# The last tile's embedding in two column halves, and the other tile's last residual on ScalarE and GpSimd

**Profiler page.** The page is one execution under the profiler, slowest core; times in us unless marked ns, Lnnn a source line. Parts: engine busy times, 40 slices in busy tenths (PEclk is TensorE's granted clock), DMA queues, the critical chain, the costliest instruction groups (busy, mean ns, idle before and its releaser), DMA issues.

```text
span 2074.5 us, 30465 instructions; the slowest of 8 cores (2070.4 to 2074.5 us)
## 1 busy us (share of the span) xinstructions
PE 2006.8 (97%) x10566; PEld 1028.8 (50%) x10744; DVE 1125.2 (54%) x1801; ACT 837.3 (40%) x1338; POOL 81.5 (4%) x154
## 2 busy tenths in 40 slices
PE   5999999999999999999999999999999999999996
PEld 3566656666555444444444444444444444444442
DVE  2667574313875848421576666741177575753137
ACT  4463164213656317321474613531166540742125
POOL 0000000000000000000000000000000000000000
PEclk9999999999999999999999999999999999999998
DMA  8436335444433633645486433444344434345342
GB/s 191 79 62 132 62 62 90 84 72 79 95 62 62 124 70 63 101 72 92 95 201 161 99 73 74 82 72 82 61 102 72 71 83 81 62 72 102 62 71 82
DMA packets 37236, 182.09 MB, mean 88 GB/s; under 512 B 3424, under 2 KB 6624, under 8 KB 19168
## 3 DMA queue, kind: packets, MB, share of 16 engines
q0 software_dynamic: 22624, 147.87, 40.9%
q1 hardware_dynamic: 13920, 31.17, 4.6%
q10 hardware_dynamic: 544, 1.08, 0.2%
HBM read 311.19 MB, written 12.58 MB: 156 GB/s over the span
## 4 chain that ended last, share of the span: by engine, by line
PE 89%; DVE 4%; issue 3%; ACT 3%; DMA 1%; DVEq 0%; ACTq 0%; SPq 0%
PE PS L358 69%; PE PS L375 10%; PE PS L442 5%; PE PS L395 1%; PE PS L483 1%; ACT U1A L669 1%; PE PS L451 1%; DVE XA L1263 1%; DMA XA<-xT 1%; PE PS L469 1%; ACT U1B L669 1%; PE PS L401 0%; DVE XB L1255 0%; DVE U1B L1230 0%; ACT TMP L796 0%
## 5 line engine op out<-in xcount | busy, mean ns | idle before, releaser
L358 PE MATMUL PS<-U0A,WB 128*128 128x512 bf16 (+2 forms) x2268 | 398.8, 333 | 4.1 <-ACT U56A L738 1.7
L358 PE MATMUL PS<-U0B,WB 128*128 128x512 bf16 x1755 | 392.3, 379 | 1.9
L358 PEld LDWEIGHTS PS<-U0A,WB 128*128 128x128 bf16 x2304 | 223.9, 98 | 166.0 <-issue 3.4
L358 PEld LDWEIGHTS PS<-U0B,WB 128*128 128x128 bf16 x1792 | 174.0, 98 | 203.5
L783 ACT ACTIVATE TMP<-PS 128x512 f32<-128x512 f32 (+1 forms) x256 | 150.7, 598 | 238.5 <-PE PS L358 213.1
L669 ACT ACTIVATE U1A<-PS 128x512 f32<-128x512 f32 (+1 forms) x64 | 37.2, 600 | 423.4 <-PE PS L375 216.8
L1519 POOL DMA_DIRECT2D WB<-wst x138 | 73.5, 533 | 1860.3 <-PE PS L358 1272.6
L358 PE MATMUL PS<-U3A,WB 128*128 128x512 bf16 (+1 forms) x634 | 117.9, 337 | 0.3
L358 PE MATMUL PS<-U3B,WB 128*128 128x512 bf16 x502 | 116.3, 379 | 0.5
L1230 DVE TENSOR_TENSOR U1A<-U1A 128x512 bf16<-128x512 f32 (+3 forms) x64 | 44.2, 690 | 98.1 <-ACT U1A L669 98.1
L358 PE MATMUL PS<-U2A,WB 128*128 128x512 bf16 (+1 forms) x474 | 91.3, 337 | 0.3
(11 more groups left out here) (204 smaller groups left out, 2768.2 us busy)
## 6 DMA issues: line engine op xcount, KB each, us to landing
WB<-wst POOLq DMA_DIRECT2D x132, 1024.0 KB, 9.2
wfold<-WB SPq DMA_DIRECT2D x4, 1024.0 KB, 4.9
outT<-XA SPq DMA_DIRECT2D x16, 256.0 KB, 4.4
outT<-XB SPq DMA_DIRECT2D x16, 256.0 KB, 5.7
WB<-wfold POOLq DMA_DIRECT2D x4, 1024.0 KB, 5.2
WB<-wst POOLq DMA_DIRECT2D x6, 512.0 KB, 5.6
XB<-xT SPq DMA_DIRECT2D x4, 512.0 KB, 13.2
U2A<-wsT SPq DMA_DIRECT2D x4, 512.0 KB, 6.4
```

Of the source, the lines that this page charges most:

```text
L358: m = e.matmul(PS[:, bk, 0:w], WB[:, b, k * kstride + fi * 128: k * kstride + (fi + 1) * 128], rhs(k, c0, c0 + w), start=(k == 0), stop=(k ...
```

**Old kernel.**

| | before |
|---|---|
| time, median of 3 runs | 2077.94 us (2076.75 to 2078.1) |
| profiled execution: its own time | 2076.34 us |
| its span (slowest core; all cores 2070.4 to 2074.5) | 2074.5 us |
| TensorE matmul busy | 2006.8 us, 97% of the span |
| VectorE / ScalarE / GpSimd busy | 1125.2 us (54%) / 837.3 us (40%) / 81.5 us (4%) |
| from 2034.40 to 2055.70 us: TensorE / VectorE / ScalarE busy | 20.36 / 14.97 / 14.04 us of 21.30 |
| from 2055.70 to 2075.00 us: TensorE / VectorE / ScalarE busy | 1.13 / 11.24 / 4.86 us of 19.30 |

**Task.**

```python
def rmsnorm(x, g):
    xf = x.astype(jnp.float32)
    y = xf * lax.rsqrt(jnp.mean(xf * xf, axis=-1, keepdims=True) + EPS)
    return (y * g.astype(jnp.float32)).astype(x.dtype)
...
    for i in range(DEPTH):                     # DEPTH = 2, D_MODEL = 1024, SEQ = 4096, BATCH = 4
        h = rmsnorm(x, pre_mix_g[i])
        proj = h @ w_in[i] + b_in[i]                                  # (B, S, 5120)
        ...
        x = x + rmsnorm(merged @ w_o[i], post_mix_g[i])
        h = rmsnorm(x, pre_ffn_g[i])
        f = jnp.square(jax.nn.relu(h @ w_ff1[i])) @ w_ff2[i]          # 1024 -> 4096 -> 1024
        x = x + rmsnorm(f, post_ffn_g[i])
        # ---- gated per-layer input embedding ----
        gate = jax.nn.sigmoid(x @ w_ple_gate[i])
        e = p[i] @ w_ple_proj[i]                                      # 256 -> 1024
        x = x + rmsnorm(gate * e, post_ple_g[i])
    return x
```

**Modification.** Of tile B in the last pass, the whole embedding (gate, projection, sigmoid, product, squares, sum, reciprocal root, residual, store) is done for columns 0 to 255 and then for columns 256 to 511, by instructions of half the width. The sum of squares of the first half is put into the second half's matmuls, after the eighth of them. Of tile A in the last pass, the residual moves off VectorE: ScalarE multiplies the 8 chunks by the norm's gain (`gain`), GpSimd multiplies them by the reciprocal root and adds them to the residual. In the last pass the orders of ScalarE and VectorE are new, and ScalarE loads two function tables more (`sigmoid_table` between the halves, `ln_table` ahead of the last two squares).

```diff
+
+        self.halves = [(OWN0, OWN0 + TT // 2), (OWN0 + TT // 2, COLS)] if p == NPASS - 1 and s == B else [self.r]
 
 
...
@@ -492,10 +502,14 @@
 
                 def ends(i):
                     return (aG[s](p, i),)
-                side("G", mG, s, p, 0, block(p, GATE0), xb, ready, ends, g.cbs, between)
-                for oc in range(4):
-                    proj(oc)
-                rows("G", mG, s, p, 4, block(p, GATE1), xb, ready, ends, g.cbs, after=proj)
+                for half, (a, b) in enumerate(g.halves):
+                    if half:
+                        def between():
+                            sums(s, p, PLE)
+                    side("G", mG, s, p, 8 * half, block(p, GATE0), xb, ready, ends, blocks(a, b), between)
+                    for oc in range(4):
+                        proj(8 * half + oc)
+                    rows("G", mG, s, p, 8 * half + 4, block(p, GATE1), xb, ready, ends, blocks(a, b), after=proj)
 
             q.wait_ge(*dInit(0, 0))
...
@@ -628,13 +642,13 @@
                 if p + 1 < NPASS:
                     sums(A, p + 1, PRE)
                     mask_totals(p + 1)
-            sums(B, NPASS - 1, PLE)
+            sums(B, NPASS - 1, PLE, 1)
...
@@ -783,18 +799,31 @@
                     e.activation(out=view(TMP[:, n % 3, 0:g.n], g.cbs), in_=ps(("F1", s, p, i), g.cbs),
                                  func=AF.Relu).then_inc(aR[s].hit(p, i), 1)
 
+            def gain(p, *every):
+
+                for dc in every:
+                    y = S[A].f(PLE_O, dc, *SPAN[p][A].r)
+                    q.wait_ge(*dE[A](p, dc))
+                    e.activation(out=y, in_=y, func=AF.Identity, scale=cv(SPAN[p][A].l, V_POSTPLE, dc)).then_inc(aY.hit(p, dc), 1)
+
+            def ln_table():
+                e.activation(out=EPSD[:], in_=EPSC[:], func=AF.Ln)
...
@@ -974,6 +1003,8 @@
                 x_copy(B, p, 7)
                 gate(A, p, 7)
                 squares(A, p, PLE, 6, 7)
+                if p + 1 == NPASS:
+                    gain(p, 0, 1)
                 rsqrt(A, p, PLE)
                 sigmoid_table()
                 if p + 1 < NPASS:
...
@@ -993,17 +1024,31 @@
                     rs_exp(A, p + 1, PRE)
                     squares(B, p, PLE, 6, 7)
                 else:
-                    gate(B, p, 0, 1, 2, 3)
+                    gate(B, p, 0, 1, 2, 3, 4)
                     squares(B, p, PLE, 0, 1, 2)
-                    gate(B, p, 4)
+                    gain(p, 2)
+                    gate(B, p, 5)
                     squares(B, p, PLE, 3)
-                    gate(B, p, 5)
-                    squares(B, p, PLE, 4)
+                    gain(p, 3)
                     gate(B, p, 6)
-                    squares(B, p, PLE, 5)
+                    squares(B, p, PLE, 4, 5)
+                    gain(p, 4)
                     gate(B, p, 7)
                     squares(B, p, PLE, 6, 7)
-                rsqrt(B, p, PLE)
+                    gain(p, 5, 6)
+                    rsqrt(B, p, PLE)
+                    sigmoid_table()
+                    gate(B, p, 8, 9, 10, 11, 12)
+                    squares(B, p, PLE, 8, 9, 10)
+                    gain(p, 7)
+                    gate(B, p, 13)
+                    squares(B, p, PLE, 11)
+                    gate(B, p, 14)
+                    squares(B, p, PLE, 12, 13)
+                    gate(B, p, 15)
+                    ln_table()
+                    squares(B, p, PLE, 14, 15)
+                rsqrt(B, p, PLE, 0 if p + 1 < NPASS else 1)
 
...
@@ -1229,20 +1274,21 @@
                             q.wait_ge(*dSq[s](p, dsq(j, dc - 1)))
                     e.tensor_tensor(out=out, in0=s0, in1=t, op=ALU.add).then_inc(dSq[s].hit(p, dsq(j, dc)), 1)
 
-            def mul(s, p, j, d0):
+            def mul(s, p, j, d0, h=0):
 
                 g, T = SPAN[p][s], S[s]
+                a, b = g.halves[h] if j == PLE else g.r
                 if j == PLE:
-                    q.wait_ge(*dE[s](p, d0 + 1))
-                    q.wait_ge(*aRs[s](p, 7))
+                    q.wait_ge(*dE[s](p, 8 * h + d0 + 1))
+                    q.wait_ge(*aRs[s](p, 7 + 2 * h))
                 else:
                     n = (0 if j == MIX else 4) + d0 // 2
                     q.wait_ge(*dO[s](p, n))
                     q.wait_ge(*aO[s](p, n))
                     q.wait_ge(*aRs[s](p, 3 if j == MIX else 5))
-                o = T.f(O_UNITS[j], d0, *g.r, 2)
-                e.tensor_tensor(out=o, in0=o, in1=T.rb(*g.r).unsqueeze(1).broadcast_to([128, 2, g.n]), op=ALU.mult).then_inc(
-                    dM[s].hit(p, {MIX: 0, FFO: 4, PLE: 8}[j] + d0 // 2), 1)
+                o = T.f(O_UNITS[j], d0, a, b, 2)
+                e.tensor_tensor(out=o, in0=o, in1=T.rb(a, b).unsqueeze(1).broadcast_to([128, 2, b - a]), op=ALU.mult).then_inc(
+                    dM[s].hit(p, {MIX: 0, FFO: 4, PLE: 8}[j] + 4 * h + d0 // 2), 1)
 
...
@@ -1466,26 +1515,42 @@
                 gated(A, p, 5, 6, 7)
                 if p + 1 < NPASS:
                     sgu_mask(p + 1)
-                mul(A, p, PLE, 0)
-                mul(A, p, PLE, 2)
-                gated(B, p, 0, 1, 2)
-                mul(A, p, PLE, 4)
-                mul(A, p, PLE, 6)
-                add_ple(A, p, 0, 1)
-                gated(B, p, 3)
-                add_ple(A, p, 2, 3)
-                gated(B, p, 4)
-                add_ple(A, p, 4, 5, 6, 7)
                 if p + 1 < NPASS:
+                    mul(A, p, PLE, 0)
+                    mul(A, p, PLE, 2)
+                    gated(B, p, 0, 1, 2)
+                    mul(A, p, PLE, 4)
+                    mul(A, p, PLE, 6)
+                    add_ple(A, p, 0, 1)
+                    gated(B, p, 3)
+                    add_ple(A, p, 2, 3)
+                    gated(B, p, 4)
+                    add_ple(A, p, 4, 5, 6, 7)
                     sgu_low(p + 1)
-                gated(B, p, 5, 6, 7)
-                if p + 1 < NPASS:
+                    gated(B, p, 5, 6, 7)
                     sgu_bias(p + 1, *range(6))
                     h_norm(A, p + 1, *range(8))
                     sgu_bias(p + 1, 6, 7)
+            p = NPASS - 1
+            gated(B, p, *range(8))
+            mul(B, p, PLE, 0)
+            gated(B, p, 8, 9)
+            mul(B, p, PLE, 2)
+            gated(B, p, 10)
+            mul(B, p, PLE, 4)
+            gated(B, p, 11)
+            mul(B, p, PLE, 6)
+            add_ple(B, p, 0, 1)
+            gated(B, p, 12)
+            add_ple(B, p, 2, 3)
+            gated(B, p, 13)
+            add_ple(B, p, 4, 5)
+            gated(B, p, 14)
+            add_ple(B, p, 6, 7)
+            gated(B, p, 15)
             for d0 in (0, 2, 4, 6):
-                mul(B, NPASS - 1, PLE, d0)
-            add_ple(B, NPASS - 1, *range(8))
+                mul(B, p, PLE, d0, 1)
+                add_ple(B, p, 8 + d0, 9 + d0)
 
...
@@ -1518,6 +1583,16 @@
                     n = 2048 if j in SHORT_BLKS else BLK
                     e.dma_start(out=WB[:, b, 0:n], in_=wst[g.l, j, :, 0:n]).then_inc(w_in[b].h, 16)
 
+            g, T = SPAN[NPASS - 1][A], S[A]
+            for dc in range(8):
+                o = T.f(PLE_O, dc, *g.r)
+                q.wait_ge(*aY(g.p, dc))
+                q.wait_ge(*aRs[A](g.p, 7))
+                e.tensor_tensor(out=o, in0=o, in1=T.rb(*g.r), op=ALU.mult).then_inc(pM.hit(g.p, dc), 1)
+                q.wait_ge(*pM(g.p, dc))
+                xv = T.x(dc, *g.r)
+                e.tensor_tensor(out=xv, in0=xv, in1=o, op=ALU.add).then_inc(pR.hit(g.p, dc), 1)
...
@@ -1541,9 +1616,11 @@
 
             def store(s, p):
                 t = SPAN[p][s].t
-                for dc in range(8):
-                    q.wait_ge(*dR[s](p, 8 + dc))
-                    e.dma_start(out=outT[:, dc, t * TT:(t + 1) * TT], in_=S[s].x(dc, OWN0, COLS)).then_inc(s_out[s], 16)
+                for i in range(8 * len(SPAN[p][s].halves)):
+                    half, dc = divmod(i, 8)
+                    a, b = SPAN[p][s].halves[half]
+                    q.wait_ge(*(pR(p, i) if s == A and p + 1 == NPASS else dR[s](p, 8 + i)))
+                    e.dma_start(out=outT[:, dc, t * TT + a - OWN0:t * TT + b - OWN0], in_=S[s].x(dc, a, b)).then_inc(s_out[s], 16)
 
```

More of the change, by code:

```diff
@@ L96, in __init__ @@
     def __init__(self, p, s):
+        self.p = p
         self.st, self.l = divmod(p, L)
@@ L266, in build_nc @@
         s_fold = [[sem("fold%d%d" % (l, h)) for h in range(2)] for l in range(L)]
-        v_halo = [10, 8, 8, 8]
+        v_halo, twice = [10, 8, 8, 8], [8, 8, 8, 16]
         mU, mZ, mV = pair("mU", 8), pair("mZ", 8), pair("mV", 8, v_halo)
@@ L272, in build_nc @@
         mPA, mPB, mO = pair("mPA", 8), pair("mPB", 8), pair("mO", 8)
-        mF1, mF2, mG, mE = pair("mF1", 32), pair("mF2", 8), pair("mG", 8), pair("mE", 8)
-        mS = pair("mS", 5)
+        mF1, mF2 = pair("mF1", 32), pair("mF2", 8)
+        mG, mE = pair("mG", twice, 8), pair("mE", twice, 8)
+        mS = pair("mS", [5, 5, 5, 6], 5)
```

(92 more changed lines are left out.)

**Outcome.** About level: a run takes 0.29% more time than it did.

| | before | after |
|---|---|---|
| time, median | 2078.02 us | 2084.19 us |
| ratio after/before, 95% interval | | 1.0029, 1.0019 to 1.0039 |
| profiled execution: its own time | 2076.34 us | 2086.5 us |
| its span (slowest core, core 0) | 2074.5 us | 2084.9 us |
| first embedding matmul of tile B, core 0 (range over the cores) | 2034.5 us (2030.4 to 2034.5) | 2039.4 us (2031.0 to 2039.4) |

What follows compares the result with a forecast made beforehand. The prediction took the last 40 us, TensorE's last gate matmuls then a serial chain ending in VectorE alone, as what the change acts on. Minus 4.5 plus about 3 us, minus 1 to 2 in all, gave 2076.8 us, range 2072 to 2082.5.

Steps and rivals of the forecast that it cites:

- GpSimd's part: Tile A's last residual on GpSimd: about 30 us for 16 operations; possible hold-up of VectorE's first-half residual left unpriced.
- ScalarE's added work: Tile B's last embedding: 16 more half-wide instructions some 2 us, six gains 3 us, norm and table loads between halves 3.5 us.
- 5 us of slack: ScalarE before the change, in the last 40 us: roughly 5 us of slack against its added work.
- a net of minus 1 to 2 us: Whole change at the kernel's end: minus 4.5 us plus about 3 us, minus 1 to 2 us in all.
- The named way to the slower side: GpSimd and VectorE obstruct each other, first-half norm late, TensorE and ScalarE idle, last sum 9 us later: 2082.5 us; slower 0.18.
- The residual at the end: VectorE after the last reciprocal root: 9.9 us becomes 5.2 to 5.5 us with only the second half left; about 4.5 go.
- The sum of 5.2 to 5.5 us: Second half's residual on VectorE: four multiplications at about 0.6 us and eight additions at about 0.37 us.
- The lateness of the last norm: Tile B's last sum of squares, delayed by ScalarE's added work beyond its slack: 1 to 4 us later than before.
- half-wide matmuls: TensorE in tile B's halves: little lost to halving, since 264-column matmuls follow each other at 0.11 us, about half of full.
- Half-wide sigmoids: ScalarE's gates in tile B's halves: about 0.3 us each, not 0.26.

**Why the prediction was wrong.**

- **The outcome.** Forecast were 2076.8 us, within 2072 to 2082.5, and most likely no change; measured were 2084.19 us against 2078.02, slower by 0.19 to 0.39%. The kernel is slower because GpSimd's arithmetic on tile A and VectorE's residual of tile B's first half hold each other up, in a place where ScalarE and TensorE wait for VectorE (a square of ScalarE stood 3.80 us for a product that came behind VectorE's long additions): with GpSimd's 16 operations left out, the stretch from tile B's first embedding matmul to the end fell from 45.5 to 41.2 us (40.0 before), and the very VectorE instructions that took 1.35, 1.42 and 2.88 us took 0.68, 0.68 and 0.87. (A time with a plus, below, counts from the start of that stretch on core 0.)
- **The step that failed.** The prediction set GpSimd's part to zero in its sum: GpSimd "has about 30 us for 16 operations before it would set the end". That asks whether GpSimd finishes in time, and it did: it ended at +30.6 of 45.5 us. What it cost was VectorE's time, 4.4 us by the instructions' lengths. The text said that GpSimd "may hold up VectorE's first-half residual meanwhile; no row prices that", and then carried no term for it. There was no slack to take it up: in the prediction's own terms ScalarE's added work, 2, 3 and 3.5 us, already exceeded its 5 us of slack. Forecast was a net of minus 1 to 2 us; the stretch was 1.2 us longer than before without GpSimd's arithmetic and 5.5 us longer with it, so the missing term is the larger part of the miss, 4.3 us. The named way to the slower side was GpSimd and VectorE in each other's way, a first-half norm that comes late, a last sum 9 us later and 2082.5 us; the slower side had a chance of 0.18. Its first half is what happened, and the last sum came 11.2 us later; but the first half's norm was not what was late (its exponential ended at +20.5, and at +19.7 with the halves alone), the products behind VectorE's residual were.
- **The residual at the end.** Forecast: about 4.5 us go. Measured: 10.0 us from the last exponential to VectorE's last addition became 6.5, and the last store's landing 0.5 us less, so 4.0 us go. The sum of 5.2 to 5.5 us has one multiplication and two additions every 1.34 us, and they start every 1.59 us: they take 0.69 and 0.44 us in place of 0.6 and 0.37, and each pair of additions starts 0.10 us behind the end of the multiplication that it needs.
- **The lateness of the last norm.** Forecast: the last sum 1 to 4 us later, at a net of minus 1 to 2 us. Measured: 11.2 us later, and 6.9 us without GpSimd's arithmetic, so ScalarE's part was too small as well. Of this, 1.7 us come back right behind the sum, a saving that the forecast left out: the table load now runs ahead of the last squares, and from the last sum to the last exponential 2.8 us became 1.1. The last exponential so ends 9.5 us later, and the runs split that: with the halves alone 4.2; the gains on ScalarE 1.0 more (halves with gains, without GpSimd: +32.54 against +31.55 with the halves alone, whose VectorE still carries tile A's residual, so that the gains proper may weigh a little more); GpSimd's arithmetic 4.3.
- **The halves by themselves.** With tile A's residual back on VectorE and the halves kept, the stretch was 40.3 us: plus 0.3, not minus 1 to 2 us. About 3.9 us saved at the end, 4.2 lost ahead of it. Of the loss, the norm between the halves (a logarithm, an exponential and two table loads) was worth 2.0 us, measured in the changed kernel without GpSimd's arithmetic. That is less than the 3.7 us for which it holds ScalarE, since the second half's matmuls then wait for the first half's sum of squares. The other part was not separated further.
- **Tile A's residual by itself.** With tile B whole, moving it to ScalarE and GpSimd made the stretch 41.4 us, plus 1.4; with GpSimd's operations left out of that kernel it was 37.7. Freeing VectorE is worth 2.3 us there (the last exponential comes 2.3 us earlier), and GpSimd takes 3.8 back, because it ends at +32.5 and tile B's residual begins at +25.1. So neither part pays alone. In both kernels with GpSimd's arithmetic, GpSimd is still at work when VectorE begins a residual from SBUF of its own, at +20.6 in the changed kernel and at +25.1 here.
- **What was right.** TensorE loses nothing to half-wide matmuls as such: at its full clock they follow each other at 0.11 us, as the 264-column matmuls of the first pass do. Half-wide sigmoids cost 0.30 us each, as worked out from the full ones and a one-column activation.

How the two engines hold each other up can be read from the ends of their instructions: where they met, a VectorE multiplication ended 0.55 us after the GpSimd operation's end, a GpSimd operation 1.12 to 1.13 us after the multiplication's end, turn by turn. The rule is in the Trainium skill, page "SBUF — State Buffer", section "Who interferes with whom": a VectorE instruction with two operands in SBUF contends with a GpSimd instruction that reads SBUF, and the ports that they share are an exclusive lock. The trace agrees: VectorE's multiplications from SBUF grew from 0.69 to as much as 1.42 us and a pair of its additions from 0.88 to 2.88, and its products, with one operand in PSUM, stayed at 0.41 us. By that rule the overlap had to be looked for at the first half's residual, before any time for a GpSimd operation was known.

**What to carry to other kernels.**

Work moved to GpSimd is not free because GpSimd is idle: list VectorE's instructions that read two SBUF operands in the time that GpSimd will need, and charge to each of them that meets a GpSimd operation up to that operation's time (here 1.1 us), unless VectorE has slack there. Splitting the last tile to shorten the serial end pays only if the engine that carries the extra norm has the slack for it; here the halves alone saved 3.9 us at the end and cost 4.2 us ahead of it. Where several short changes meet in one stretch, measure that stretch on every core from the trace, since the whole time scatters by as much as the effect.

**What the runs showed of the hardware.**

- A GpSimd multiplication or addition of two 128x512 fp32 tiles took 1.26 to 1.28 us undisturbed, one every 1.3 us. The Trainium skill, page "GPSIMD Engine Reference", section "3.1 Elementwise — side-by-side cycle accounting", gives 4497 ns for an addition of 2,048 fp32 elements; a quarter, 1.12 us, is an estimate from that, and the trace has 0.15 us more.
- Both engines pay, and they take turns: beside VectorE's multiplications of 1,024 elements a row, GpSimd's operations took 2.06 to 2.24 us, and the VectorE multiplications 8.5 us for four in place of 4.7. Turn by turn a multiplication ends 1.08 us after the GpSimd operation's end, and a GpSimd operation 1.12 us after the multiplication's.
- The loss hangs on the operands: VectorE's 0.41 us products with one operand in PSUM ran between and beside the same GpSimd operations without growing.
- On three of the eight cores (1, 2 and 4) the stretch of the changed kernel is 0.6 to 0.9 us longer than on the other five. There TensorE's granted clock falls to 0.50, its level of 1.2 GHz, from about +10 to +13.5, and matmuls of 256 columns follow each other at 0.21 us; on the other five cores it is 1.00 (2.4 GHz) there, and they follow at 0.11. The same fall is on core 1 without GpSimd's arithmetic, where the stretch is 42.2 us and not 41.2, on two cores with the norm between the halves left out too (40.0 and 40.2 us and not 39.2), and on seven cores with that norm alone left out. The kernel before, the halves alone and the kernels with tile B whole have no such fall there on any core. TensorE had stood still for 2.1 us shortly before it, waiting for a sigmoid, but it had on core 0 too, so why it falls on some cores only stays open. The fence is the changed kernel's timeline on core 1, where the stretch starts at 2031.49: eight matmuls in 1.91 us at the lower clock, and in 1.04 at the full one.

```profile
2041.13 0.38 PE L493 MATMUL PS<-S,WB 128*128 128x256 bf16 x2 [2.08 <-ACT TMP L825]
...
2043.22 1.91 PE L365 MATMUL PS<-U2B,WB 128*128 128x256 bf16 x8
...
2045.25 1.04 PE L365 MATMUL PS<-U2B,WB 128*128 128x256 bf16 x8
```
